# State space with the skip written into PSUM by ScalarE, plain scatters of the experts' rows, and a finish that adds them up

### What does this kernel compute?

```python
# state space (16 heads of 64, state 128)
a_cs = jnp.cumsum(a, axis=-1)
decay = jnp.exp(jnp.where(causal, seg, -jnp.inf))
m = cb[:, :, :, None] * decay
y_diag = jnp.einsum("bcgels,bcsgep->bclgep", m, x)          # x = xh * dt
decay_to_end = jnp.exp(a_cs[..., -1:] - a_cs)
chunk_states = jnp.einsum("bclgn,bcgel,bclgep->bcgepn", Bc, decay_to_end, x)
...
y = (y + xh * d_skip[:, None])
y_ssd = rmsnorm(y * jax.nn.silu(z), ssd_norm_g)
# experts: gate = group weight * expert weight, two experts for each token
y_sorted = out[dest] * gate.reshape(-1)[order][:, None]
y = zeros((T * TOP_K, D)).at[order].set(y_sorted).reshape(T, TOP_K, D).sum(axis=1)
# end
return rmsnorm(x + y, final_g)
```

### Which lines change?

In the state space, TensorE opens each of the two PSUM banks of the output with a matmul of two bfloat16 identities, ScalarE overwrites them with the skip term (a Copy with the skip factor as its scale), and the heads' matmuls add onto that; output and gating go by bank. The x_end product moves from VectorE to GpSimd, the exponentials of the chunk ends move to the projection stage, and the first chunk's row sums are loaded and masked during the convolution. Experts' rows are scattered plainly, without the gate, into 2048 rows of DRAM, one for each token and pick; the residual stays in SBUF (no store of it), routing builds no gates by slot and issues the first two gathers itself. The finish loads the two rows of each token (1024 KB a tile of 128 tokens, eight tiles), and VectorE multiplies by the gates and adds.

```diff
+            first_rows.load(sp)
...
-            pool.wait_ge(y_lo_done, NY)
+            first_rows.mask(pool)
+            pool.wait_ge(first_rows.masked, 1)
...
+    def ends(self, act):
+        act.wait_ge(self.vec, 9)
+        act.activation(self.to_end[:, :, :], self.a_left[:, :, :], ACT.Exp)
+        act.activation(self.chunk_decay[:, :, :], self.a_total[:, :, :], ACT.Exp)
...
-                load_rows(n)
                 if n > 0:
+                    load_rows(n)
                     load_grow(n)
                 load_z(n)
...
-            mask_rows(0)
-            pool.tensor_tensor(skip_diag[:, :, :], spread(c.ident[:, :], [P, XB, P], 1), spread(d_col[:, :], [P, XB, P], 2),
-                               ALU.mult).then_inc(diag_done, 1)
+                    mask_later(pool, row_sums[s][:, q * QUARTER:(q + 1) * QUARTER, :]).then_inc(masked, 1)
+
+            def end_x(n):
+                s = n % RING
+                pool.wait_ge(x_dt_done, n + 1)
+                if n >= RING:
+                    pool.wait_ge(gain_ready, n - RING + 1)
+                pool.tensor_tensor(x_end[:, s, :, :], x_dt[:, s, :, :], per_head(to_end, n), ALU.mult).then_inc(x_end_done, 1)
...
+            def skip(n, bank):
+
+                act.wait_ge(opened, 2 * n + bank + 1)
+                for b in range(4 * bank, 4 * bank + 4):
+                    ins = act.activation(y_sum[:, b * P:(b + 1) * P], xbc[:, b, chunk(n)], ACT.Copy, scale=d_col[:, b:b + 1])
+                ins.then_inc(skipped, 1)
...
-            act.wait_ge(left_done, 1)
-            act.activation(to_end[:, :, :], a_left[:, :, :], ACT.Exp).then_inc(to_end_done, 1)
-            decays(0)
+            act.wait_ge(first_rows.masked, 1)
+            for bank in range(2):
+                skip(0, bank)
+                decays(0, (2 * bank, 2 * bank + 1))
             b_tokens(0)
-            act.activation(chunk_decay[:, :, :], a_total[:, :, :], ACT.Exp).then_inc(chunk_decay_done, 1)
             for n in range(CHUNKS):
+                if n > 0:
+                    skip(n, 0)
+                    skip(n, 1)
                 if n + 1 < CHUNKS:
-                    decays(n + 1)
+                    decays(n + 1, range(4))
...
-                last = dve.tensor_tensor(x_dt[:, s, :, :], x_tok, per_head(dt_tok, n), ALU.mult)
-                if n < CHUNKS - 1:
-                    if n >= RING:
-                        dve.wait_ge(gain_ready, n - RING + 1)
-                    last = dve.tensor_tensor(x_end[:, s, :, :], x_tok, per_head(dt_to_end, n), ALU.mult)
-                last.then_inc(x_scaled, 1)
+                    dve.wait_ge(y_ready, 2 * (n - RING) + 2)
+                dve.tensor_tensor(x_dt[:, s, :, :], x_tok, per_head(dt_tok, n), ALU.mult).then_inc(x_dt_done, 1)
...
-            def gate(n):
+            def gate(n, bank):
                 s = n % RING
-                dve.wait_ge(y_ready, n + 1)
+                half = y_sum[:, bank * HALF:(bank + 1) * HALF]
+                blocks = slice(4 * bank, 4 * bank + 4)
+                dve.wait_ge(y_ready, 2 * n + bank + 1)
                 if n > 0:
                     dve.wait_ge(past_scaled, n)
-                    dve.tensor_tensor(y_sum, y_sum, y_past[:, :, :].rearrange("p b l -> p (b l)"), ALU.add).then_inc(y_added, 1)
-                    dve.wait_ge(y_added, n)
+                    dve.tensor_tensor(half, half, y_past[:, blocks, :].rearrange("p b l -> p (b l)"), ALU.add).then_inc(y_added, 1)
+                    dve.wait_ge(y_added, 2 * (n - 1) + bank + 1)
                 dve.wait_ge(z_loaded[s], DMA * (n // RING + 1))
-                dve.tensor_tensor(gated[:, :, chunk(n)], y_sum.rearrange("p (b l) -> p b l", b=XB), z_chunk[:, s, :, :],
+                dve.tensor_tensor(gated[:, blocks, chunk(n)], half.rearrange("p (b l) -> p b l", b=4), z_chunk[:, s, blocks, :],
                                   ALU.mult).then_inc(gated_done, 1)
...
             def within(n):
+
                 s = n % RING
-                if n == 0:
-                    pe.wait_ge(diag_done, 1)
-                else:
-                    pe.wait_ge(gated_done, n)
-                pe.wait_ge(x_scaled, n + 1)
+                pe.wait_ge(x_dt_done, n + 1)
                 for b in range(XB):
                     bank, cols = 4 + b // 4, slice((b % 4) * P, (b % 4 + 1) * P)
-                    pe.matmul(ps[:, bank, cols], skip_diag[:, b, :], xbc[:, b, chunk(n)], start=True, stop=False)
+                    if b % 4 == 0:
+                        pe.wait_ge(skipped, 2 * n + b // 4 + 1)
                     if 2 * b % QUARTER == 0:
                         pe.wait_ge(m_done, 4 * n + 2 * b // QUARTER + 1)
                     for half in range(2):
                         h = 2 * b + half
                         last = pe.matmul(ps[half * HP:(half + 1) * HP, bank, cols], x_dt[:, s, h, :], decay[:, s, h, :],
-                                         start=False, stop=True)
-                last.then_inc(y_ready, 1)
-
+                                         start=False, stop=b % 4 == 3)
+                    if b % 4 == 3:
+                        last.then_inc(y_ready, 1)
+
+            def open_y(n):
+
+                for bank in range(2):
+                    if n > 0:
+                        pe.wait_ge(gated_done, 2 * (n - 1) + bank + 1)
+                    pe.matmul(ps[:, 4 + bank, :], c.ident_bf[:, :], spread(c.ident_bf[:, :], [P, 4, P], 1),
+                              start=True, stop=False).then_inc(opened, 1)
+
+            open_y(0)
             products_of_b(0)
             turn_x(0)
             for n in range(CHUNKS):
...
-                sp.wait_ge(added, RING + t + 1)
-                sp.dma_start(sum_tiles[ds(t, 1)].rearrange("a p d -> p (a d)"), row(x2, t)).then_inc(summed, DMA)
...
+            pool.memset(weights.x_rows[:, :, :], 0.0).then_inc(x_cleared, 1)
+            pool.wait_ge(x_cleared, 1)
+            pool.wait_ge(source_ready, 1)
+            for n in range(RING):
+                weights.gather(pool, n, gather_src)
...
-            act.wait_ge(gates_ready, 1)
-            act.activation(slot_gate[:, :], ps[:, 4, 0:BLOCKS], ACT.Copy)
...
-            pe.wait_ge(parts_ready, 1)
-            for part in range(GATE_PARTS):
-                for j in range(TOPK * TT):
-                    last = pe.matmul(ps[:, 4, 0:BLOCKS], at_slot[:, j, :], in_block_gate[:, part, j, :],
-                                     start=part == 0 and j == 0, stop=part == GATE_PARTS - 1 and j == TOPK * TT - 1)
-            last.then_inc(gates_ready, 1)
...
-            flat_gates = gates[:, :, :].rearrange("p k t -> p (k t)")
-            then(dve.tensor_copy(gate_parts[:, 0, :], flat_gates))
-            then(dve.tensor_tensor(gate_rest[:, 0, :], flat_gates, gate_parts[:, 0, :], ALU.subtract))
-            then(dve.tensor_copy(gate_parts[:, 1, :], gate_rest[:, 0, :]))
-            then(dve.tensor_tensor(gate_rest[:, 1, :], gate_rest[:, 0, :], gate_parts[:, 1, :], ALU.subtract))
-            then(dve.tensor_copy(gate_parts[:, 2, :], gate_rest[:, 1, :]))
-            for part in range(GATE_PARTS):
-                ins = dve.tensor_tensor(in_block_gate[:, part, :, :], in_block[:, :, :],
-                                        bc(gate_parts[:, part, :], [P, TOPK * TT, BLOCKS], 2), ALU.mult)
-            ins.then_inc(parts_ready, 1)
...
             def scatter(n):
                 s = n % RING
                 pool.wait_ge(y_ready, n + 1)
-                if n > 0:
-                    pool.wait_ge(scattered[1 - s], DMA * ((n + 1) // RING))
-                pool.indirect_dma_start(out=sum_rows, out_offset=bass.IndirectOffsetOnAxis(ap=gather_src[:, n:n + 1], axis=0),
-                                        in_=y_out[:, s, :], in_offset=None, bounds_check=SEQ - 1, oob_is_err=False,
-                                        compute_op=ALU.add).then_inc(scattered[s], DMA)
-
-            pool.memset(x_rows[:, :, :], 0.0).then_inc(x_cleared, 1)
-            pool.wait_ge(x_cleared, 1)
-            for n in range(RING):
-                gather(n)
+                pool.indirect_dma_start(out=y_rows, out_offset=bass.IndirectOffsetOnAxis(ap=scatter_dst[:, n:n + 1], axis=0),
+                                        in_=y_out[:, s, :], in_offset=None, bounds_check=TOPK * SEQ - 1, oob_is_err=False).then_inc(scattered[s], DMA)
+
             for n in range(NE + 1):
                 if n + RING < NE:
-                    gather(n + RING)
+                    pool.wait_ge(x_turned, n + 1)
+                    weights.gather(pool, n + RING, gather_src)
                 if n > 0:
                     scatter(n - 1)
...
-                act.activation(y_out[:, n % RING, :], banks(ps, 5, 2), ACT.Copy, scale=slot_gate[:, n:n + 1]).then_inc(y_ready, 1)
+                act.activation(y_out[:, n % RING, :], banks(ps, 5, 2), ACT.Copy).then_inc(y_ready, 1)
...
-                load(sp, t)
```

(136 more changed lines are left out.)

107 lines of the change are left out of this document (50 added, 57 removed).

### What did one profiled run look like?

The page is one execution under the profiler, slowest core; times in us unless marked ns, Lnnn a source line. Parts: engine busy times, 40 slices in busy tenths (PEclk is TensorE's granted clock), DMA queues, the critical chain, the costliest instruction groups (busy, mean ns, idle before and its releaser), DMA issues. The chain is left out here.

```text
span 1802.3 us, 20271 instructions
## 1 busy us (share of the span) xinstructions
PE 1619.7 (90%) x7889; PEld 1312.4 (73%) x7889; DVE 1025.1 (57%) x1003; ACT 879.2 (49%) x1028; POOL 394.1 (22%) x266
## 2 busy tenths in 40 slices
PE   6999989999989999697999897399999999999990
PEld 5788767777878788465788686388887877777770
DVE  5100154444454465475632533788888888888872
ACT  5311154444444322364421322278777777777762
POOL 2222143232221432155332000101111111111110
PEclk8999989999999999798999898599999999999995
DMA  5222111112122110562331433589999999999965
GB/s 154 82 94 74 45 25 41 42 36 65 54 53 66 53 52 24 152 188 84 120 122 64 163 106 145 213 322 382 376 373 370 366 354 370 354 356 361 354 229 207
DMA packets 165659, 319.46 MB, mean 177 GB/s; under 512 B 28080, under 2 KB 105008, under 8 KB 156352
## 3 DMA queue, kind: packets, MB, share of 16 engines
q1 hardware_dynamic: 154624, 295.13, 46.7%
q0 software_dynamic: 9216, 16.81, 3.7%
q10 hardware_dynamic: 1728, 6.29, 1.0%
HBM read 292.90 MB, written 42.04 MB: 186 GB/s over the span
## 5 line engine op out<-in xcount | busy, mean ns | idle before, releaser
L2406 DVE TENSOR_TENSOR weights_lo<-weights_raw,weights_hi 128x2048 fp32r<-128x2048 f32 x192 | 437.3, 2291 | 87.2 <-ACT weights_hi L2347 87.0
L2347 ACT ACTIVATE weights_hi<-weights_raw 128x2048 fp32r<-128x2048 f32 x192 | 366.1, 1918 | 115.9 <-DMA weights_raw<-in_w 67.7
L250 PE MATMUL ps<-h_hi,w_hi 128*128 128x512 f32 x768 | 310.1, 404 | 4.8 <-ACT gate_stage L1027 3.2
L250 PE MATMUL ps<-h_lo,w_hi 128*128 128x512 f32 x768 | 304.5, 396 | 0.0
L250 PE MATMUL ps<-h_hi,w_lo 128*128 128x512 f32 x768 | 304.3, 396 | 0.0
L445 POOL TENSOR_TENSOR w_lo<-w_raw,w_hi 128x1024 fp32r<-128x1024 f32 x48 | 118.1, 2460 | 390.5 <-ACT w_hi L441 389.9
L250 PEld LDWEIGHTS ps<-h_hi,w_hi 128*128 128x128 f32 x768 | 145.3, 189 | 37.7 <-issue 5.7
L2324 POOL DMA_INDIRECT sum_rows<-y_out,gather_src x32 | 61.9, 1933 | 497.8 <-ACT y_out L2360 497.8
L250 PEld LDWEIGHTS ps<-h_hi,w_lo 128*128 128x128 f32 x768 | 144.7, 188 | 35.3
L250 PEld LDWEIGHTS ps<-h_lo,w_hi 128*128 128x128 f32 x768 | 145.1, 189 | 31.3
L2477 PE MATMUL ps<-weights_hi,x_hi 128*128 128x512 f32 x512 | 161.4, 396 | 0.0
(11 more groups left out here) (321 smaller groups left out, 2660.1 us busy)
## 6 DMA issues: line engine op xcount, KB each, us to landing
weights_raw<-in_w SPq DMA_DIRECT2D x256, 512.0 KB, 6.7
weights_raw<-in_w SPq DMA_DIRECT2D x64, 1024.0 KB, 12.9
w_raw<-in_w_in SPq DMA_DIRECT2D x48, 512.0 KB, 4.0
row_sums<-a_rows SPq DMA_DIRECT2D x8, 1024.0 KB, 6.8
gate<-gate_rows SPq DMA_DIRECT2D x16, 512.0 KB, 4.3
gate_rows<-gate_stage SPq DMA_DIRECT2D x28, 256.0 KB, 4.6
x_all<-in_x SPq DMA_DIRECT2D x8, 512.0 KB, 7.2
silu_z<-stage ACTq DMA_DIRECT2D x8, 512.0 KB, 2.6
```

The costliest lines, as they stand in the source:

```text
L250: ins = pe.matmul(out[n], a, b[n], start=opens, stop=closes)
L2347: act.activation(weights.hi[:, s, :, :], weights.raw[:, r, :, :], ACT.Copy).then_inc(w_hi_done[s], 1)
L2406: dve.tensor_tensor(weights.lo[:, s, :, :], weights.raw[:, r, :, :], weights.hi[:, s, :, :].bitcast(F32), ALU.subtract).then_inc(w_lo_done ...
```

### How long did it take before?

| | |
|---|---|
| median of 3 runs | 1808.87 us (1807.65 to 1810.59) |
| profiled execution, and its span | 1804.09 us, 1802.3 us |
| busy over the span: PE, DVE, ACT, POOL | 1619.7, 1025.1, 879.2, 394.1 us |
| state space: first instruction, and the seven y_past products (one a chunk) | 741.3 us; from 766.6 to 837.8 us |
| state space, 750 to 850 us: PE busy, granted clock | 89.4 us, 0.93 and 0.96 of full speed |
| routing: first instruction, and the first gather in the experts stage after it | 1117.9, 1151.7 us |
| experts, 1200 to 1700 us: PE busy in each 50 us, DMA share of 16 engines | 46.2 to 49.9 us, 0.98 to 1.02 |
| finish: first load issued, first landed, last norm product begun | 1777.1, 1783.1, 1794.7 us |

### What did the forecast say?

TensorE was taken to bound the state space, DMA and nearly PE the experts. Terms of minus 24 and plus 21 us on 1808.9 gave 1805, leaning lower: 1804 us predicted, range 1790 to 1819.

### Faster or slower?

Change in run time: -1.1%.

| | before | after |
|---|---|---|
| median (4 runs each) | 1808.26 us | 1788.96 us (1788.5 to 1789.4) |
| ratio, 95% interval | | 0.9891 (0.9874 to 0.9909) |
| profiled execution, and its span | 1804.09, 1802.3 us | 1788.50, 1786.7 us |
| start to first instruction of routing | 1117.9 us | 1107.6 us |
| from there to the first scatter | 82.5 us | 86.1 us |

The five stretches differ by -10.3, +3.6, -23.5, -2.6 and +17.1 us, together -15.6 us, which is the difference of the two spans. The medians differ by 19.3 us, since the profiled execution of the kernel before was one of its quicker ones; where those 4 us lie the traces don't tell. The time at which routing begins varies between executions: three kernels with the same code up to there (this one and two of the experiments) reached it at 1107.6, 1106.6 and 1101.5 us.

The account below looks back on a forecast made before the run.

Parts of the forecast that it names:

- The experts stage: Experts: without adding in DRAM, 21 us of transfer time go, but PE's idle time limits the gain; minus 7 us.
- the cap: Experts: DMA is full and PE nearly so, so PE's idle time limits the gain to 7 us.
- The last scatter: End of experts: a plain last scatter lands some 4 us sooner, before the next stage; minus 4 us.
- The state space: State space: period near 10.8 us, 8 us saved over seven chunks and 2 us at the start; minus 10 us.
- Routing: Routing: 3.7 us of gate products and casts leave VectorE's chain, but earlier gathers hold GpSimd and the stage's end; minus 3 us.
- The finish: Finish: VectorE does three products a tile, about 4.1 us, 33 us for eight tiles against 11; plus 21 us.
- The strongest way to the other side: State space gains nothing, adding in DRAM is free, finish is longer: 1819 us; chance of slower 0.26.
- the main sum: Whole kernel: minus 24 plus 21, or minus 3 on 1808.9, giving 1805 us, leaning slightly lower.

### Why the direction was right and the size wrong

The forecast was 1804 us, 1790 to 1819, a gain of 4 to 5 us. The kernel took 1788.96 us, ratio 0.9891 (0.9874 to 0.9909). The main cause of the 19 us is the adding in DRAM, which the experts' scatters no longer do; it is worth more than the whole gain, since the finish grew by 17 us. In the old kernel, with only the add operand of its scatters left out, the time fell from 1808.0 to 1780.7 us, by 27.3; in the new kernel, with the add put back, it rose from 1789.0 to 1815.3.

**The experts stage: minus 7 was forecast, 23.5 us came. This is the step that failed.** It had the cause and its first number right: the gathers and scatters cost 3.9 us of DMA time a MB against 2.6 for the weights, and the excess, 21 us, was named as the adding. They measured 2.6 us a MB afterwards. What went wrong was the cap, "PE's idle time caps the gain", set at 7 us with no row behind that size, and nothing was said of what TensorE waited for. It waited for gathered rows, which landed late: in the old trace its weight loads stood idle for them 23.9 us of the 500 between 1200 and 1700 us, and this went to nothing (to 0.3 us when only the add was left out of the old kernel, and back to 27.2 us when it was put into the new one). TensorE's busy column gave 483.2 us of these 500, so 16.8 us of idle time, and even that is too little: a matmul is booked with some 390 ns and the next starts 0.23 us after it, so a small gap before the next is booked as busy. The Trainium skill, Perfetto Trace Analysis, section "Identifying the Most-Contended Engine", says that the share of matmul busy time is no good measure of how near TensorE is to its limit, and names the busy share of weight loads, beside the share of peak arithmetic, instead. By that rule, the trace agrees: the weight loads' busy time was 400.0 us of these 500 before and is 419.8 after, a factor of 0.953, and the experts' period fell from 18.65 to 17.81 us, a factor of 0.955. The old trace also had the pace without any model: its first four scatters came 17.8 us apart, the later ones up to 19.4 us. Twenty-nine periods at 0.84 us are 24 us, the gain that was there to be read.

**The last scatter: minus 4 forecast, 2.6 us came.** With the add left out alone, the time from the last scatter to the finish fell from 13.9 to 11.2 us. The mechanism held, at two thirds of the size.

**The state space: minus 10 forecast, 10.3 us came.** The forecast period, the time from chunk to chunk, was 10.8 us and 10.8 us were measured. Its parts came a little otherwise: 3.9 us at the start for 2, and 6.5 us over six periods for 8 over seven. The old mixer with the new experts' side took 1799.1 us, 10.1 above the changed kernel. Putting only the diagonal skip matmuls back cost 6.9 us, with a period of 11.4 us; the rest of the 10 goes, by difference, to the other parts of the change there (early row sums, x_end on GpSimd, gating by bank), which were not parted further. ScalarE's writes into PSUM do stand in the loop, as was forecast: between 775 and 828 us all of its waiting, 7.4 us, is for the matmuls that open PSUM for them, and these wait for the gating of the chunk before. Its own work came out at 9.5 us a chunk (56.4 us busy of 64), where some 10.4 were forecast.

**Routing: minus 3 forecast, plus 3.6 us came, and this step had the wrong sign.** The gate products and their casts did go, 3.7 us, but VectorE's chain to the row numbers got only 2.1 us shorter (28.5 us after routing began, 30.6 before), because its first copy lost 1.6 us beside the fill of the gathers' buffer, which now stands in routing. And the two gathers that routing now issues hold its end: the experts stage begins 36.1 us after routing did, 31.1 before. The forecast said that they hold the stage and still counted a gain. With the gathers moved back to the experts stage and nothing else changed, the kernel took 1780.6 us, 8.4 us less, and the experts stage began 29.0 us after routing did. Here the change gives away nearly a third of what it could have gained.

**The finish: plus 21 forecast, plus 17.1 us came.** VectorE's three products a tile take 3.9 us a tile, 4.1 was forecast. The rest of the miss is the end: the last product ends 3.0 us before the span does, where it was 6.4 us. The stores now leave 3.9 us apart instead of 1.4, and land in 3.5 us (median) instead of 6.5.

The strongest way to the other side that was named, the adding free in DRAM and no gain in the state space, did not happen in either half. Nor do its terms add up to the 1819 us given for it: without the gains in the state space and from the adding, 1808.9 less 3 for routing plus 21 for the finish is 1827. In the main sum the slips are small: 1808.9 less 3 is 1806 and not 1805, and 33 less 11 us in the finish is 22. The misses also hid each other in part: 16.5 us too little from the experts and 3.9 too much for the finish, against 6.6 and 1.4 us the other way in routing and at the last scatter.

### What carries over to other kernels?

When two limits are close, don't cap a gain by the bound engine's busy column. Look for the instruction before which that engine waits, add up its waits (here 23.9 us before the transposes of gathered rows), and ask what makes their releaser late. Then look for a stretch of the same trace in which the suspected limit doesn't act (here the first experts) and compare its period with the later one. Price every queue in DMA time for each MB: here a queue half as dear again as its neighbour, in a stage that waited for DMA, was worth its whole excess. Work started early at the end of a stage helps only if no barrier waits for the engine that starts it, and only if its result is what the next stage needs first.

### What did the hardware show that was not expected?

A scatter that adds in DRAM costs about twice a plain one in DMA time. This is an estimate from the queue's shares: the queue of gathers and scatters took 3.9 us a MB with the adding and 2.6 without; with 2.6 for the gathers, which are half of the 16.4 MB, the adding half comes to about 5.2 us a MB. GpSimd's own part is longer too, 1.96 us for each issue with the add and 1.38 us without it in otherwise the same kernel.

A small copy of VectorE suffered from a large fill of GpSimd beside it. The timelines of the changed kernel at the start of routing:

```profile
1108.67 1.82 POOL L2082 MEMSET x_rows<- 128x2048 f32 x1
1108.77 1.75 DVE L2120 COPY group_logits<-logits 128x32 f32<-128x32 f32 x1 [1.49 <-POOL limits L2081]
```

The same copy took 0.18 us in the kernel before, where no fill ran beside it. The Trainium skill, SBUF — State Buffer, section "Who interferes with whom", tells of a port pair that VectorE and GpSimd share and that one of them holds for a whole instruction; the two ends, 1110.49 and 1110.52 us, agree. The copy took 1.75 us in all six traces with the fill beside it. It costs 1.6 us on routing's chain.
